# Transposes of context and norm in three PSUM banks, every second P transposed by DMA, part of a down product moved to the last joint

### What is the reference?

```python
def chunked_rel_attention(h, w_qkv, rel_bias, w_out):
    ...
        scores = jnp.einsum("bqhd,bkhd->bhqk", qc, kb).astype(jnp.float32) + bias[None]
        valid = key_slot >= (LEFT_CHUNKS - n) * CHUNK
        scores = jnp.where(valid[None, None, None, :], scores, NEG_INF)
        p = jax.nn.softmax(scores, axis=-1).astype(vb.dtype)
        return jnp.einsum("bhqk,bkhd->bqhd", p, vb)
    ...
    return out @ w_out


def swiglu(h, w_gate_up, w_down):
    g, u = jnp.split(h @ w_gate_up, 2, axis=-1)
    return (jax.nn.silu(g) * u) @ w_down
...
        h = modulate(rms_norm(x, norm_gains[i, 0]), sh_m, sc_m)
...
        x = x + g_m[:, None, :] * rms_norm(h, norm_gains[i, 1])
        h = modulate(rms_norm(x, norm_gains[i, 2]), sh_f, sc_f)
        h = swiglu(h, ffn_w_gate_up[i], ffn_w_down[i])
        x = x + g_f[:, None, :] * rms_norm(h, norm_gains[i, 3])
```

### Which lines change?

In the attention part, tc and tr take banks 5 to 7 in turn with the dense products; T keeps bank 3. Steps with odd i (the second head of a pair) are no longer transposed by TensorE: ScalarE issues a transposing DMA from P to PT, right behind the exp. P has one buffer for even and one for odd steps (it had three in turn), PT one for even and two for odd steps. T of an even step stands one step earlier in the list. For the last tile of attention, the second half (columns 512 to 1023) of the down product of tile 3's feed-forward, with its residual, moves from the steps of the heads to the last joint.

```diff
--- before.py
+++ after.py
@@ -158,8 +158,8 @@
         if i < n:
             o.append(("soft", t, i))
         o += beside[len(beside) * i // n:len(beside) * (i + 1) // n]
-        if 2 <= i < n + 2:
-            o.append(("T", t, i - 2))
+        if 1 <= i < n + 1 and i % 2:
+            o.append(("T", t, i - 1))
         if 3 <= i < n + 3:
             o.append(("pv", t, i - 3))
             if (i - 3) % 8 == 7:
@@ -197,6 +197,9 @@
             nxt = ("attn", t + 1)
             prenorm = [(x, nxt, b) for b in range(NB) for x in ("sq", "xn")]
             turns = [("tr", nxt, i) for i in range(4)]
+        held = []
+        if t + 1 == N_TILES:
+            second, held = second[:8], second[8:]
         beside = first[:24] + prenorm + first[24:] + turns + second
         o += heads_items(t, beside)
         if t == 1:
@@ -205,7 +208,7 @@
         tail = [("sq", ff, 0), ("xn", ff, 0), ("sq", ff, 1), ("xn", ff, 1), ("sq", ff, 2), ("xn", ff, 2), ("sq", ff, 3), ("xn", ff, 3)]
         for b in range(NB):
             o += [("m2", st, 0, b, 0, KC), ("m2", st, 1, b, 0, KC), ("post", st, b)]
-        after = kvq_items(t + 1, "kqv") if t + 1 < N_TILES else []
+        after = kvq_items(t + 1, "kqv") if t + 1 < N_TILES else held
         for i in range(max(len(after), len(tail))):
             o += after[i:i + 1] + tail[i:i + 1]
         o += [("tr", ff, i) for i in range(4)]
@@ -230,6 +233,16 @@
 def step_of(i):
 
     return 2 * (i // 8) + i % 2, i % 8 // 2
+
+
+def buffer_of(i):
+
+    return 1 + i // 2 % 2 if i % 2 else 0
+
+
+def before_by(n, t, i):
+
+    return (t, i - n) if i >= n else (t - 1, 64 + i - n)
 
 
 def last_step(h):
@@ -469,8 +482,8 @@
         self.ctxT = sb("ctxT", [128, KC, NT], BF16, at=at)
         self.bias = sb("bias", [128, NBIAS, 640], F32, at=at + 8192)
         at += 8192 + NBIAS * 2560
-        self.P = sb("P", [128, 3, 640], BF16, at=at)
-        self.PT = sb("PT", [128, 2, 640], BF16, at=at + 3840)
+        self.P = sb("P", [128, 2, 640], BF16, at=at)
+        self.PT = sb("PT", [128, 3, 640], BF16, at=at + 2560)
         self.z = sb("z", [128, 2, 640], F32, at=at + 3840 + 2560)
         self.pair = sb("pair", [128, 2, 512], BF16, at=at + 3840 + 2560 + 5120)
         self.tres0 = sb("tres0", [128, NB, 512], F32, at=at + 3840 + 2560 + 5120 + 2048)
@@ -526,6 +539,7 @@
         self.w_load = [c("w_load%d" % s, 16) for s in range(RING)]
         self.w_bf = [c("w_bf%d" % i, 16) for i in range(len(SECOND))]
         self.kept = c("kept", 16)
+        self.PT_in = [c("PT_in%d" % i, 16) for i in range(2)]
         self.bias_in = [c("bias_in%d" % i, 16) for i in range(NBIAS)]
 
         self.mm = c("mm")
@@ -798,7 +812,7 @@
             w.wait_ge(self.exp_done, (t, i))
             bank = bank_of(item, TURN1)
             for j in range(5):
-                ins = e.transpose(out=self.psb(bank)[:, j * 128:(j + 1) * 128], in_=self.P[:, i % 3, j * 128:(j + 1) * 128], identity=self.ident[:])
+                ins = e.transpose(out=self.psb(bank)[:, j * 128:(j + 1) * 128], in_=self.P[:, i % 2, j * 128:(j + 1) * 128], identity=self.ident[:])
             ins.then_inc(mm.sem, mm.add(item))
 
         def values(item):
@@ -808,18 +822,21 @@
                 bank_of(("pv", t, i // 8), PV1)
             if i == 0:
                 w.wait_ge(self.v_done, (t, NB - 1, 1))
-            w.wait_ge(self.PT_done, (t, i))
+            if i % 2:
+                w.wait_ge(self.PT_in[i // 2 % 2], (t, i))
+            else:
+                w.wait_ge(self.PT_done, (t, i))
             c0 = (2 * qb + h % 2) * 64
             for j in range(5):
                 kb = qb + j
                 rhs = self.V[:, (t - 1) % 2 if kb < NB else t % 2, kb % NB, h * 64:(h + 1) * 64]
-                ins = e.matmul(ps[:, PV1[0], c0:c0 + 64], lhsT=self.PT[:, i % 2, j * 128:(j + 1) * 128], rhs=rhs, start=(j == 0), stop=(j == 4))
+                ins = e.matmul(ps[:, PV1[0], c0:c0 + 64], lhsT=self.PT[:, buffer_of(i), j * 128:(j + 1) * 128], rhs=rhs, start=(j == 0), stop=(j == 4))
             ins.then_inc(mm.sem, mm.add(item))
 
         def turn_ctx(item):
             _, t, hp = item
             w.wait_ge(self.norm_done, (t, hp))
-            bank = bank_of(item, TURN1)
+            bank = bank_of(item, MAIN1)
             for qb in range(NB):
                 ins = e.transpose(out=self.psb(bank)[:, qb * 128:(qb + 1) * 128], in_=self.pair[:, hp % 2, qb * 128:(qb + 1) * 128], identity=self.ident[:])
             ins.then_inc(mm.sem, mm.add(item))
@@ -829,7 +846,7 @@
         for item in ORDER:
             kind = item[0]
             second = second or kind == "k"
-            main, turn = (MAIN1, TURN1) if second else (MAIN0, TURN0)
+            main, turn = (MAIN1, MAIN1) if second else (MAIN0, TURN0)
             if kind == "ada":
                 ada(item, main)
             elif kind == "turn":
@@ -966,11 +983,21 @@
         def exp(item):
             _, t, i = item
             h, qb = step_of(i)
-            if i >= 3:
-                w.wait_ge(mm, ("T", t, i - 3))
+            before = before_by(2, t, i)
+            if before[0] and i % 2:
+                w.wait_ge(self.PT_in[before[1] // 2 % 2], before)
+            elif before[0]:
+                w.wait_ge(mm, ("T",) + before)
             w.wait_ge(self.z_done, (t, i))
-            e.activation(out=self.P[:, i % 3, :], in_=self.z[:, i % 2, :], func=AF.Exp, bias=self.st(96 + i % 3), scale=-1.0,
+            e.activation(out=self.P[:, i % 2, :], in_=self.z[:, i % 2, :], func=AF.Exp, bias=self.st(96 + i % 3), scale=-1.0,
                          accum_out=self.st(104 + 8 * (h // 2 % 2) + 2 * qb + h % 2)).then_inc(self.exp_done.sem, self.exp_done.add((t, i)))
+            if i % 2:
+                before = before_by(4, t, i)
+                if before[0]:
+                    w.wait_ge(mm, ("pv",) + before)
+                w.wait_ge(self.exp_done, (t, i))
+                e.dma_start_transpose(out=self.PT[:, buffer_of(i), :].rearrange("p (a b) -> p a b", b=128), in_=self.P[:, 1, :]).then_inc(
+                    self.PT_in[i // 2 % 2].sem, self.PT_in[i // 2 % 2].add((t, i)))
 
         def ctx(item):
             _, t, hp = item
@@ -1196,7 +1223,7 @@
             w.wait_ge(mm, item)
             if i >= 2:
                 w.wait_ge(mm, ("pv", t, i - 2))
-            e.tensor_copy(out=self.PT[:, i % 2, :], in_=self.psb(bank[item])[:, 0:640]).then_inc(self.PT_done.sem, self.PT_done.add((t, i)))
+            e.tensor_copy(out=self.PT[:, 0, :], in_=self.psb(bank[item])[:, 0:640]).then_inc(self.PT_done.sem, self.PT_done.add((t, i)))
 
         def norm(item):
             _, t, hp = item
```

### What does the profiler show before the change?

One profiled execution on the slowest core, in us unless ns is written; L12 is line 12 of the kernel. 1 busy time (PEld: TensorE's weight loads), 2 busy tenths in 40 slices (PEclk: granted clock), 3 DMA queues, 4 the chain that ended last, 5 costly groups with the idle time before them and its releaser, 6 DMA issues.

```text
span 2242.6 us, 30033 instructions; the slowest of 8 cores (2232.1 to 2242.6 us)
## 1 busy us (share of the span) xinstructions
PE 2002.8 (89%) x11936; PEld 990.3 (44%) x11936; DVE 970.1 (43%) x1884; ACT 841.9 (38%) x1611; POOL 175.6 (8%) x394
## 2 busy tenths in 40 slices
PE   2899999999899999989979898888988889997698
PEld 0444444444344444434434444444444444554243
DVE  0365556423233232205644436644366444765232
ACT  2444455222223222343533435434354343443311
POOL 2001112001011010110100100001000010000100
PEclk9899999999999999998989899989999889998699
DMA  9966769738979688588672644327443274334441
GB/s 195 171 162 151 174 148 190 174 74 162 190 203 180 140 160 172 165 170 192 146 158 90 227 152 148 127 80 249 154 142 118 98 249 151 118 102 160 150 146 71
DMA packets 69940, 348.13 MB, mean 155 GB/s; under 512 B 8772, under 2 KB 8774, under 8 KB 49224
## 3 DMA queue, kind: packets, MB, share of 16 engines
q1 hardware_dynamic: 59336, 269.65, 36.5%
q0 software_dynamic: 10464, 76.55, 24.3%
HBM read 367.67 MB, written 80.74 MB: 200 GB/s over the span
## 4 chain that ended last, share of the span: by engine, by line
PE 79%; DMA 8%; DVE 6%; ACT 5%; issue 2%; POOL 1%; SPq 0%; another core or an unknown queue 0%; DVEq 0%; ACTq 0%; POOLq 0%
PE ps L710 42%; PE ps L744 21%; DMA x<-wunits 4%; PE ps L765 3%; PE ps L789 3%; PE ps L801 3%; ACT hT L906 2%; PE ps L664 2%; DMA bias<-bias_t 2%; PE ps L703 2%; DMA slot<-wunits 2%; DVE PT L1199 1%; PE ps L816 1%; DVE z L1191 1%; ACT P L972 1%
## 5 line engine op out<-in xcount | busy, mean ns | idle before, releaser
L710 PE MATMUL ps<-hT,slot 128*128 128x512 bf16 x4704 | 1078.9, 386 | 8.7 <-ACT hT L906 7.0
L710 PEld LDWEIGHTS ps<-hT,slot 128*128 128x128 bf16 x4704 | 451.6, 99 | 556.5 <-issue 46.9
L744 PE MATMUL ps<-slot,act 128*128 128x512 bf16 x1904 | 444.6, 389 | 3.0 <-DVE act L1105 3.0
L972 ACT ACTIVATE P<-z,stats 128x640 bf16<-128x640 f32 x256 | 211.7, 827 | 387.1 <-DVE stats L1191 350.7
L744 PEld LDWEIGHTS ps<-slot,act 128*128 128x128 bf16 x1904 | 183.2, 100 | 222.1 <-issue 26.0
L1191 DVE CUSTOM_DVE_ANT_0 z<-ps,bias 128x640 f32<-128x640 f32 x256 | 208.9, 817 | 108.4 <-PE ps L789 68.6
L1112 DVE SCALAR_TENSOR_TENSOR th<-th,ps 128x512 f32<-128x512 f32 x198 | 135.6, 685 | 239.3 <-ACT th L953 239.3
L1160 DVE TENSOR_TENSOR tres<-ps,G 128x512 f32<-128x512 f32 x144 | 99.6, 692 | 314.6 <-ACT junk L943 274.0
L953 ACT ACTIVATE th<-ps 128x512 f32<-128x512 f32 x198 | 117.4, 593 | 302.4 <-PE ps L710 302.0
L1199 DVE COPY PT<-ps 128x640 bf16<-128x640 bf16 x256 | 124.6, 487 | 165.1 <-PE ps L801 165.1
L801 PE MATMUL ps<-ident,P 128*128 128x128 bf16 x1280 | 121.8, 230 | 66.6 <-DVE PT L1199 36.2
(11 more groups left out here) (79 smaller groups left out, 1219.9 us busy)
## 6 DMA issues: line engine op xcount, KB each, us to landing
slot<-wbf SPq DMA_DIRECT2D x111, 1024.0 KB, 7.3
x<-x SPq DMA_DIRECT2D x141, 512.0 KB, 4.9
slot<-wunits POOLq DMA_DIRECT2D x29, 1024.0 KB, 23.2
wbf<-wunits POOLq DMA_DIRECT2D x23, 1024.0 KB, 23.3
bias<-bias_t SPq DMA_DIRECT2D x64, 320.0 KB, 4.6
wbf<-slot SPq DMA_DIRECT2D x15, 1024.0 KB, 43.4
x<-xa SPq DMA_DIRECT2D x28, 512.0 KB, 9.5
x<-wunits POOLq DMA_DIRECT2D x24, 512.0 KB, 12.3
```

The source lines that it names most:

```text
L710: ins = e.matmul(ps[:, bank, :], lhsT=W[:, kc, c0:c0 + 128], rhs=self.hT[:, kc, :], start=(kc == 0), stop=(kc == KC - 1))
L744: ins = e.matmul(ps[:, bank, :], lhsT=lhsT, rhs=W[:, j - j0, :], start=(j == 0), stop=(j == last - 1))
L972: e.activation(out=self.P[:, i % 3, :], in_=self.z[:, i % 2, :], func=AF.Exp, bias=self.st(96 + i % 3), scale=-1.0, accum_out=self.st(104 ...
```

### How long did it take before?

| | |
|---|---|
| time, median of 3 runs | 2246.75 us |
| profiled execution | 2244.42 us, span 2242.6 us |
| TensorE busy (matmul) | 2002.8 us (89%) |
| VectorE busy | 970.1 us (43%) |
| ScalarE busy | 841.9 us (38%) |
| granted TensorE clock of the core shown, mean | 0.937 |
| chain that ended last, by engine | PE 79%, DMA 8%, DVE 6%, ACT 5% |
| TensorE busy from 1130 to 1350 us (heads of one tile) | 187.70 of 220.00 us, granted clock 0.88 |
| TensorE busy from 2073 to 2118 us (last joint) | 22.81 of 45.00 us, granted clock 0.65 |

### What was predicted before the run?

TensorE was taken to pace attention, losing mostly to bank 3. Gains of 36 us (transposes), 57 us (waits) and 14 us (joint) sum to 107 us; less 20 us for DMAs, about 2160 us, between 2115 and 2225 us.

### Did it help?

The kernel now needs 2.4% more time.

The changed kernel is slower: ratio to the kernel before 1.0244, 95% interval 1.0211 to 1.0278. The profiled execution took 2302.51 us, with a span of 2300.7 us.

What follows compares the result with a forecast made beforehand.

Steps and rivals of the forecast that it cites:

- the price of the DMAs: 128 transposing DMAs of 160 KB, one buffer of P: landing in 3 to 5 us, some ScalarE issue time, 20 us lost.
- What bounds the kernel, and bank 3: Attention from 1022 us: TensorE paces, losing mostly to the transposes' shared bank 3; half of 114 us of waits returns, 57 us.
- The moved product: Last joint before the final feed-forward: the moved down product fills the 14 us TensorE waits for xn.
- The DMA's landing: Transposes of odd steps' P: expected to land in 3 to 5 us, now and then longer behind weight loads.
- A DMA that lands within about 5.2 us costs nothing: Heads: odd exponentials start 6.25 us apart and take 0.83 us, so landings within about 5.2 us are free.
- The 36 us of TensorE's work: Heads: 128 of 256 groups of five transposes removed, 0.28 us each, saving 36 us on the pacing engine.
- The strongest way to slower: DMAs land in about 8 us, one-buffer loop 9 instead of 6.25 us, ScalarE stalls: about 2490 us; slower by over 2%: 0.15.

### Why was the prediction wrong?

The main cause: transposing half of P by DMAs from ScalarE costs 169 us. With every P back on TensorE and the rest of the change kept, the kernel took 2133.08 us, against 2302.51 us with the DMAs and 2244.42 us before. The forecast was about 2160 us. The step that failed is the price of the DMAs: the prediction had them save 36 us of TensorE's time and lose 20 us. With weight loads and casts cut, so that little traffic stood beside them, they still cost 22 to 43 us; the rest of the 169 us needs that traffic.

- **What bounds the kernel, and bank 3: right in kind, too small in size.** The prediction said that the transposes lose time to the bank that they share, and took half of 114 us of such waits back, 57 us, and 14 us in the last joint. With the banks and the moved product alone the kernel ran 111 us faster. In its lines, the waits ahead of the three kinds of transposes fell from 66.6 + 35.4 + 41.3 = 143 us to 46.0 + 3.2 + 3.4 = 53 us: about 90 us came back, though VectorE still makes every copy of P, for which T alone still waits 39.9 us. The assumption that half would return as other waits was too pessimistic. The mean granted clock of the cores, 0.934 to 0.938 of full speed before, was 0.956 to 0.962 in this run.

- **The moved product: right.** The 88 matmuls fill the last joint: the 14.4 us in which TensorE waited for the norm are gone, and from the last context transpose to the end took 167.2 us where it took 168.3 without them. The heads that lost the product got 36 us shorter in the run without DMAs; the heads of the two tiles before, which kept all their matmuls, got 17 to 19 us shorter there, so that about half of the 36 is the product's.

- **The DMA's landing: right in the middle, wrong in the tail.** The prediction expected 3 to 5 us; the median was 3.7 us. It booked "now and then longer" with 20 us. In fact 44 exponentials waited 187.4 us in sum, and 17 waits of TensorE for a DMA made 130.6 us, two of them 25.1 and 43.3 us, while GpSimd's casts were in flight, the first of them beside SyncE's weight loads as well. The packets point to the reason: the transpose alone takes 1 us, but its 256-byte packets share the engines with packets of up to 32 KB. With the casts moved away, the heads of the first tile took 81 us less (and what ran before them 80 us more); with weight loads and casts cut (the weights are then left out), the longest landing was 6.1 us instead of 51.0, and the time fell by 154 us, of which 27 us without DMAs too. The casts are not the whole of it: the heads of the first tile lost 74 us to the DMAs, those of the three tiles without casts 36, 35 and 26 us. The price was taken from the median of a larger plain load (4.6 us for 320 KB), as if size set the landing. The Trainium skill, "DMA: Bandwidth & Descriptors", section "Issuing engines are not separate DMA queues", says that DMAs of all issuing engines run on the same 16 engines and interleave; this trace agrees, with up to 644 packets of other queues between the 640 of one transpose.

- **"A DMA that lands within about 5.2 us costs nothing": wrong.** With the loads cut, landings had a median of 2.6 us, but the kernel with DMAs took 2148.86 us and its twin with every P on TensorE 2105.68 us. Instead of saving 36 us of TensorE's time, fast DMAs cost 43 us by the slowest cores, and about 22 us by the cores that had the higher clock. TensorE waited 48.9 us ahead of T (the transposes that it still does) for exponentials, against 5.8 us in the twin. With the loads kept, putting T a step later moved that wait to the copies of P and made the kernel slower (2326.20 us), which points to late exponentials rather than the place of T, but does not show it, as T then also held the even buffer of P for longer. What makes the exponentials late stays open. The candidates are ScalarE's part of the change: 128 issues of 1.2 us (154 us that no engine's busy time shows), and one buffer of P per kind of step where there were three in turn.

- **The 36 us of TensorE's work: hardly seen.** In the heads of the second tile, where a quarter of them was due, TensorE was busy 172.3 us with the DMAs, at a granted clock of 0.89, and 174.1 us with every P on TensorE and 160 transposes more, at 0.95.

- **The strongest way to slower: right in kind, not in form.** The prediction had every transpose land in about 8 us and every pair of steps pay, for 2490 us. Measured were mostly quick transposes, some whose packets took 8 to 12 us beside those of SyncE's queue, and two very late ones. The latest stopped everything: it held the next exponential, the tanh items behind it on ScalarE (VectorE waited 47.2 us for one), and the dense products behind those.

Together: 111 us gained by banks and joint, 169 us lost by the DMAs, 58 us slower by the profiled executions.

### What carries over to other kernels?

A small transfer on the critical path is priced by what else is in flight on the DMA engines when it is issued, so read the tail of landing times beside the largest casts and loads, not the median; and consider as many buffers as the longest landing needs (not tried here). When a change bundles parts, look for the part that adds a new dependence between engines: here two parts together were worth 5% and hidden by the third. Moving the disturbing traffic elsewhere helps only if nobody waits for that queue there.

### What did the runs show of the hardware?

- A transposing DMA of 128x640 bf16 held ScalarE's queue for 1.2 us per issue, where a plain issue from SyncE took 0.33 us (the bias loads). No busy row counts it.
- Its 160 KB went as 640 packets of 256 bytes: in 1 us alone (164 GB/s), in 45 us beside packets of casts. The Trainium skill, "Advanced Engine Details and Errata", section "X-Bar Transpose (TRN2)", calls transposing DMAs as fast as regular ones; this trace shows otherwise for so small a transpose: plain 8 KB packets of SyncE's queue took 0.31 us at the median, about 420 GB/s over 16 engines.
- Granted clock and gaps: in the last joint it was 0.66 of full speed (2.4 GHz) on average over 43.7 us in which TensorE was busy 22.36 us, and 0.93 over the same length after the change, with 38.85 us busy:

```profile
2074.30:2118.00 43.70, 22.36 (x104) 10.43 (x102) 11.19 (x16) 20.62 (x37) 7.50 (x16) 0.66 0.53 169
```

```profile
2133.50:2177.20 43.70, 38.85 (x193) 17.85 (x191) 19.34 (x28) 22.66 (x45) 11.77 (x24) 0.93 0.57 181
```

(The first row is from the kernel before, the second from the changed one: stretch, its length, busy time and count of PE, weight loads, VectorE, ScalarE and GpSimd, then clock, DMA share and GB/s.)
